# Passage into the feed-forward stage: order of the squares' sums, of two small groups of matmuls, and of the opening rows

### What does this kernel compute?

```python
x = x + gate1 * mix_out                              # residual
h2 = _rmsnorm(x, g_ffn) * (1.0 + scale2) + shift2    # x * rsqrt(mean(x*x) + EPS) * g, then modulated
up = jnp.einsum('bsd,df->bsf', h2, w_up)
up = _dwconv_centred(up, conv_w, conv_b)             # three taps along the tokens
act, lin = jnp.split(up, 2, axis=-1)
ffn = jnp.einsum('bsf,fd->bsd', jax.nn.gelu(act) * lin, w_down)
return x + gate2 * ffn
```

### What does the change do?

Five edits. On TensorE, the first half's statistics come after row block 3 of the second half's tail instead of 2, and its spread after block 5 instead of 3; the second half's statistics come after the fourth step of part 1 of set 0 instead of the first step of part 0 of set 1, and its spread after the third step of part 1 of set 1 instead of the first step of part 1 of set 0. The first rows of the second half go by whole rows in the order (0,0), (1,0), (1,1), (0,1) instead of two rows interleaved. On GpSimd, the second half's pair sums wait for the first half's diagonal. On VectorE the sums over the squares take blocks 6 and 7 before the pair 4+5, and those of the second half stand between the scalings of its pieces 5 to 7.

```diff
--- before.py
+++ after.py
@@ -732,9 +732,9 @@
                         for n in range(3):
                             ins = tail_pass(bank, d, 1, j, n, j == 0 and n == 0, j == 1 and n == 2)
                     ins.then_inc(full[slot_of(where, f"W{d}")].sem, 1)
-                    if d == 2:
+                    if d == 3:
                         statistics_of(mid, 0)
-                    if d == 3:
+                    if d == 5:
                         spread_mid(mid, 0)
 
             def statistics_of(mid, half):
@@ -778,10 +778,11 @@
                             pe.wait_ge(*b_lo.at(mid, part * KQ + k + 1))
                             for l in range(2):
                                 row(s, l, 0, w[l], *at_k, (2,), False, part == 1 and k == KQ - 1)
-                            if part == 0 and s == 1 and k == 0:
+                            if part == 1 and s == 0 and k == 3:
                                 statistics_of(mid, 1)
-                            if part == 1 and s == 0 and k == 0:
+                            if part == 1 and s == 1 and k == 2:
                                 spread_mid(mid, 1)
+
                 def second_half(s, l, part, w, k):
 
                     piece, low = ((6, hc_hi[seq][:, 5, :, :]), (2, hc_lo[seq][:, 2, :, :]))[part]
@@ -789,12 +790,12 @@
                     return row(s, l, 1, w, piece, low, k, (0, 1, 2), part == 0 and k == 0, part == 1 and k == KQ - 1)
 
                 pe.wait_ge(*mid_scaled.at(mid, 2 * KQ))
-                for s in range(2):
-                    w = [weight_piece(where, ("open", s, 2 * l)) for l in range(2)]
-                    for k, l in itertools.product(range(KQ), range(2)):
-                        if s == 0 and k == 0 and l == 1:
-                            pe.wait_ge(*mid_scaled.at(mid, 4 * KQ))
-                        second_half(s, l, 0, w[l], k)
+                for s, l in ((0, 0), (1, 0), (1, 1), (0, 1)):
+                    w = weight_piece(where, ("open", s, 2 * l))
+                    if (s, l) == (0, 1):
+                        pe.wait_ge(*mid_scaled.at(mid, 4 * KQ))
+                    for k in range(KQ):
+                        second_half(s, l, 0, w, k)
                 for s, l in itertools.product(range(2), range(2)):
                     w = weight_piece(where, ("open", s, 1 + 2 * l))
                     for k in range(KQ):
@@ -1615,6 +1616,8 @@
                 for q in range(4, 6):
                     piece_low(where, q)
                 for half in range(2):
+                    if half:
+                        pool.wait_ge(*diag_done.at(mid, 1))
                     for a, b in ((0, 1), (2, 3), (4, 5)):
                         pool.wait_ge(*sq_done.at(mid, KC * half + b + 1))
                         dst, other = (sq[seq][i][:, half_of(half)] for i in (a, b))
@@ -1693,14 +1696,14 @@
 
             def square_sum(mid, seq, half, n):
 
-                if n < 2:
-                    dve.wait_ge(*sum_low.at(mid, 3 * half + 2 + n))
+                if n in (0, 3):
+                    dve.wait_ge(*sum_low.at(mid, 3 * half + (2 if n == 0 else 3)))
                 else:
-                    dve.wait_ge(*sq_done.at(mid, KC * half + 5 + n))
+                    dve.wait_ge(*sq_done.at(mid, KC * half + 6 + n))
                 if n:
                     dve.wait_ge(*sum_all.at(mid, 4 * half + n))
                 dst = sq[seq][0][:, half_of(half)]
-                dve.tensor_tensor(dst, dst, sq[seq][(2, 4, 6, 7)[n]][:, half_of(half)], ALU.add).then_inc(sum_all.sem, 1)
+                dve.tensor_tensor(dst, dst, sq[seq][(2, 6, 7, 4)[n]][:, half_of(half)], ALU.add).then_inc(sum_all.sem, 1)
 
             def mean_square(mid, half):
 
@@ -2205,15 +2208,14 @@
                 b_low(mid, seq, 2)
                 tail_update(mid, seq, 1, 7)
                 b_low(mid, seq, 3)
-                square_sum(mid, seq, 1, 0)
                 scale_mid(mid, seq, 4)
-                for n in range(1, 4):
-                    square_sum(mid, seq, 1, n)
                 for n in range(5, 8):
                     scale_mid(mid, seq, n)
+                    square_sum(mid, seq, 1, n - 5)
                     b_low(mid, seq, n - 1)
+                square_sum(mid, seq, 1, 3)
+                b_low(mid, seq, 7)
                 mean_square(mid, 1)
-                b_low(mid, seq, 7)
                 diagonal(mid, (1,))
                 scale_mid(mid, seq, 8)
                 for n in range(9, 16):
```

### Where does the old version spend its time?

How to read it: one execution, slowest core, us unless ns; L and a number is a source line. 1 busy time by engine, 2 the same in 40 slices (tenths; PEclk the granted TensorE clock), 3 DMA queues, 4 the chain that set the end, 5 groups by cost and what they waited for, 6 DMA issues and landing times. The chain is left out here.

```text
span 2802.4 us, 31860 instructions
## 1 busy us (share of the span) xinstructions
PE 2733.0 (98%) x12703; PEld 2225.4 (79%) x12703; DVE 1767.0 (63%) x2196; ACT 831.9 (30%) x1089; POOL 1111.6 (40%) x704
## 2 busy tenths in 40 slices
PE   6999999999999999999989999999999999999998
PEld 4687788888778888888778888888877788888876
DVE  4553635545877777666766545373768776677766
ACT  5111111111543333333551111111136333333332
POOL 1212122222356666566421221222233666666662
PEclk8999999999999999999999999999999999999999
DMA  6403211120111121111231110202101111111211
GB/s 255 140 25 107 105 46 48 38 63 23 45 45 46 53 68 46 46 54 52 91 113 48 45 49 26 60 31 70 38 23 51 55 45 46 60 45 60 62 38 76
DMA packets 204756, 170.56 MB, mean 61 GB/s; under 512 B 8369, under 2 KB 181697, under 8 KB 201537
## 3 DMA queue, kind: packets, MB, share of 16 engines
q1 hardware_dynamic: 199713, 150.69, 17.2%
q10 hardware_dynamic: 4896, 17.83, 1.6%
HBM read 160.10 MB, written 8.39 MB: 60 GB/s over the span
## 5 line engine op out<-in xcount | busy, mean ns | idle before, releaser
L1565 POOL TENSOR_TENSOR f_w<-f_raw,f_w 128x512 fp32r<-128x512 f32 x376 | 544.0, 1460 | 533.0 <-ACT f_w L1205 532.3
L661 PE MATMUL ps<-hc_hi,f_w 128*128 128x512 f32 x2240 | 691.9, 390 | 1.5 <-DVE u_sb L1761 1.5
L1541 POOL TENSOR_TENSOR w_split<-w_raw,w_split 128x1024 fp32r<-128x1024 f32 x104 | 254.0, 2445 | 864.4 <-ACT w_split L1118 864.4
L625 PE MATMUL ps<-h_hi,w_split 128*128 128x512 f32 x1792 | 501.6, 395 | 0.0
L661 PEld LDWEIGHTS ps<-hc_hi,f_w 128*128 128x128 f32 x2240 | 418.6, 188 | 94.0 <-DVE u_sb L1761 6.4
L825 PE MATMUL ps<-a_split,f_w 128*128 128x512 f32 x1920 | 450.9, 392 | 11.7 <-DVE xT L1815 9.1
L825 PEld LDWEIGHTS ps<-a_split,f_w 128*128 128x128 f32 x1920 | 356.7, 188 | 99.8 <-DVE xT L1815 23.0
L661 PE MATMUL ps<-hc_lo,f_w 128*128 128x512 f32 x1120 | 435.8, 389 | 0.0
L625 PEld LDWEIGHTS ps<-h_hi,w_split 128*128 128x128 f32 x1792 | 332.6, 188 | 84.2 <-issue 17.6
L1205 ACT ACTIVATE f_w<-f_raw 128x512 fp32r<-128x512 f32 x376 | 226.1, 623 | 448.1 <-PE ps L825 207.5
L992 PE MATMUL ps<-w_split,h_hi 128*128 128x512 f32 x1024 | 319.0, 393 | 7.6 <-DVE h_lo L1680 5.5
(11 more groups left out here) (207 smaller groups left out, 3310.5 us busy)
## 6 DMA issues: line engine op xcount, KB each, us to landing
f_raw<-in_w_up SPq DMA_DIRECT2D x168, 256.0 KB, 3.2
w_raw<-in_w_in SPq DMA_DIRECT2D x56, 512.0 KB, 3.9
f_raw<-in_w_down SPq DMA_DIRECT2D x88, 256.0 KB, 3.2
ada_late<-in_w_ada SPq DMA_DIRECT2D x16, 1024.0 KB, 7.1
xin<-in_x ACTq DMA_DIRECT2D x16, 512.0 KB, 8.1
ada<-in_w_ada SPq DMA_DIRECT2D x8, 1024.0 KB, 8.9
w_raw<-in_w_in SPq DMA_DIRECT2D x64, 128.0 KB, 2.4
w_raw<-in_w_in SPq DMA_DIRECT2D x32, 256.0 KB, 3.1
```

Of the source, the lines that this page charges most:

```text
L625: ins = pe.matmul(ps[:, slot, b * HALF:(b + 1) * HALF], w[:, w_slot, col:col + P], a[:, k, b * HALF:(b + 1) * HALF], start=first and n == ...
L661: ins = pe.matmul(ps_row[:, half_of(PRODUCT_BANK[i])], a[:, cols], b, start=k == 0 and n == 0, stop=k == KQ - 1 and n == 2)
L1541: pool.tensor_tensor(w_lo[:, ws, :], w_raw[:, i % 2, :], w_hi[:, ws, :].bitcast(F32), ALU.subtract).then_inc(lo_done.sem, 1)
L1565: pool.tensor_tensor(piece_slot(q)[:, 1, :], piece_raw(q), piece_slot(q)[:, 0, :].bitcast(F32), ALU.subtract).then_inc(piece_lo.sem, 1)
```

### How long did it take before?

| what | us |
|---|---|
| median of 3 runs | 2797.4 (2797.4 to 2798.02) |
| the profiled execution: time, span | 2804.21, 2802.4 |
| PE busy | 2733.0 (98%) |
| DVE busy | 1767.0 (63%) |
| POOL busy | 1111.6 (40%) |
| ACT busy | 831.9 (30%) |
| PE waiting for DVE's sums at L746 (the small matmuls), whole span | 7.1, 4 times |
| PE waiting for DVE's diagonal at L752, whole span | 2.5, 2 times |
| granted PE clock from 738 to 745 us of the span | 0.52 |
| granted PE clock from 2080 to 2090, and from 2104 to 2113 us | 0.83, 0.81 |

### What was predicted before the run?

TensorE was taken to bound the kernel, idling for VectorE at the passage. The first sequence gains 0.7 us and the second loses 1.6, in sum 0.9 us more: 2798.3 us, range 2791 to 2804.

### Faster or slower?

About level: a run takes 0.19% more time than it did.

The changed kernel takes 2803.61 us (median of 16 runs, 2801.46 to 2805.75), the kernel before 2797.69 us (16 runs, 2794.97 to 2800.44). The ratio is 1.0019, 95% interval 1.0013 to 1.0026: by the ratio slower by 5.3 us, with 3.6 to 7.3 us in the interval (the two medians lie 5.9 us apart).

A forecast was written before the change was run, and what follows sets the result against it.

The forecast's parts named there:

- The direction and the figure: Whole kernel: 0.9 us slower, 2798.3 us; chances 0.2 faster by over 0.2%, 0.64 within 0.2%, 0.16 slower.
- The small matmuls fill the idles: TensorE at the passage: small matmuls moved back fill its idles for VectorE, 3.8 us for the sums in the first sequence.
- The opening rows begin 0.6 us earlier: Start of the second half's opening rows: only 0.6 us earlier, as the diagonal no longer shares its time with GpSimd.
- The second spread comes 21.4 us after the opening starts: Second spread at step 15 of the opening: 15 x 1.36 plus 1.0 us for statistics; before, 18.4 and 16.1 us.
- Product 0 starts 29.8 us behind the spread, and TensorE waits for the taps: Behind the spread: VectorE busy without a break, 27.2 us plus 2.6 of taps; TensorE reaches product 0 earlier and waits.
- the chain has 3.1 us of slack: Spread to product 0, formerly 32.9 us: 3.1 us of slack against a spread 2.4 and 4.7 us later.
- The strongest way to a slower end: Half-idle rows behind the late spread lower the clock, some 2.6 us per sequence: about 2804 us; chance of slower 0.16.

### Why the prediction missed most of the cost

The main cause of the measured outcome is the later place, in TensorE's list, of the second half's spread (the two small matmuls that lay the inverse roots over the partitions) and of the statistics that it needs. On the spread hangs a chain through VectorE, ScalarE and GpSimd. It leads to the taps for which product 0 (the first product behind the opening rows) waits, and on to `a_low`, the low part of set 1's gated activations, for which TensorE waits in its first down block (the product with `w_down`). From the spread to the end of that block it is 75.3 us. With the spread moved from step 15 to step 13 of the sixteen steps of the opening rows (a step is six matmuls), its statistics from step 12 to 9, and the rest of the change kept, the kernel took 2797.3 us instead of 2803.6 us. With the late place and its row order alone, without the new tail and the new sums, the kernel before slowed by 8.1 us (ratio 1.0029, 1.0018 to 1.0039).

- *The direction and the figure.* Forecast was 2798.3 us, 0.9 us slower, most likely within 0.2%, in a range of 2791 to 2804 us. Measured is 2803.6 us, 5.3 us slower (0.13% to 0.26%). The direction held, and the likeliest size was too small by 4.4 us. The time lies 0.4 us inside the end of the range, and the interval of the measured difference reaches over 0.2%: that the range and the 0.2% held is in part luck.
- *The small matmuls fill the idles.* TensorE's wait for the sums fell from 3.8 to 0.9 us in the first passage, and as forecast the tail's last blocks then waited for VectorE's updates, 2.0 us. With the waits that came at the end of the chain, TensorE waits as long as before, 8.5 us before and 8.7 us after from 690 to 830 us.
- *The opening rows begin 0.6 us earlier.* On the mean of the two passages they begin 0.5 us earlier after the tail's start (the tail is the run of matmuls at L706 ahead of them), but as 0.6 us later in the first and 1.6 us earlier in the second. The diagonal did take 0.69 us in place of 1.75; whether this is what won the 0.5 us isn't shown, as the same stretch took between 29.0 and 31.1 us in kernels that leave the tail unchanged. The difference goes with the clock: the mean granted clock from 716 to 729 us is 0.87 in the changed kernel and 1.00 before, and from 2080 to 2090 us 0.99 and 0.83.
- *The second spread comes 21.4 us after the opening starts.* Measured 21.38 us in both passages.
- *Product 0 starts 29.8 us behind the spread, and TensorE waits for the taps.* Measured 29.78 and 29.77 us, with waits of 1.1 and 1.2 us. VectorE isn't busy without a break behind the spread, as the forecast has it (before, 23.7 of the 26.7 us from 748.2 to 774.9 us; in between it waits for ScalarE), but the length of the chain was read rightly. Product 0 stands 0.5 us later after the tail's start in each passage, together 1.0 us; forecast were -0.7 and +1.6, together 0.9.
- *The step that failed: "the chain has 3.1 us of slack", with the sum closed at product 0.* The slack was read where the chain passes first, not where it ends. Behind the taps of set 0 come those of set 1 and a_low, and for a_low TensorE had waited already in the kernel before, 1.2 us at the first down block. In the changed kernel that wait is 2.2 us, and from product 0 to the end of the down block TensorE takes 45.5 us where it took 43.9. This adds 1.6 us in each sequence, 3.2 us in all, to the 1.0 us at product 0: 4.2 us from the tail to the end of the down block, counted over both passages. Measured at this end the slack was 1.5 us in place of 3.1.
- *The strongest way to a slower end, a clock that falls again at the half-idle rows and costs 2.6 us in each sequence.* The clock did fall there (granted clock 0.87 from 745 to 758 us), and the total came near the 2804 us named, but not by this. With the first half's small matmuls put back and the rest of the change kept, the granted clock was 1.00 there; product 0 still came 29.8 us behind the spread, TensorE waited 1.5 us for the taps in place of 1.1, and the kernel took 2802.9 us. What the clock took was time in which TensorE would have waited.

The 1.5 us of slack can be read from the traces. Before the change, spread to end took 76.8 us, after it 75.3, in both passages. ScalarE's high part of the third t_sum (a sum of pieces for the later products) was released by TensorE's rows before, and by VectorE's sum after, as the idle time in brackets tells. Two further stops follow: ScalarE's rounding of a weight piece, which waits for GpSimd's difference of two raw weight pieces, and VectorE's a_low of set 1. First the kernel before, then the changed one:

```profile
772.65 1.92 ACT L1428 ACTIVATE hc_hi<-h_full 128x2048 fp32r<-128x2048 f32 x1 [4.70 <-PE ps L765]
...
779.08 1.16 ACT L1205 ACTIVATE f_w<-f_raw 128x512 fp32r<-128x512 f32 x2 [1.80 <-POOL f_raw L1579]
...
800.36 1.23 DVE L1798 TENSOR_TENSOR a_split<-cv,a_split 128x1024 fp32r<-128x1024 f32 x1 [1.13 <-ACT a_split L1276]
```

```profile
768.80 1.92 ACT L1429 ACTIVATE hc_hi<-h_full 128x2048 fp32r<-128x2048 f32 x1 [2.54 <-DVE h_full L1733]
...
775.89 1.16 ACT L1206 ACTIVATE f_w<-f_raw 128x512 fp32r<-128x512 f32 x2 [2.46 <-POOL f_raw L1580]
...
797.17 1.23 DVE L1801 TENSOR_TENSOR a_split<-cv,a_split 128x1024 fp32r<-128x1024 f32 x1 [1.12 <-ACT a_split L1277]
```

The high part starts 25.0 us behind the spread before and 22.8 us after: 2.2 us won. From there to the rounding it is 6.4 and 7.1 us: 0.7 us lost, as a GpSimd operation on the way took 1.98 us beside one of VectorE's where it took 1.30 before. From the rounding to the end of a_low it is 22.5 us in both. So of the 3.6 and 3.7 us by which the spread is later after the tail's start, 1.5 are won back, and 2.1 and 2.2 are paid.

### What carries over to other kernels?

A small operation that feeds a long chain is not free to move to where it fills a gap: its place sets when the chain starts. Follow that chain to the last instruction for which the bounding engine waits and take the slack there; a stop on the way that looks 3 us early says nothing if a later stop is already waited for; here the last one had 1.5 us. The chain can run through work that takes nothing from it, as here through GpSimd's work on the weights, for which ScalarE's list waits ahead of the activations. And when one part of a change delays such a chain and others win time, time the parts apart: here the late spread with its row order cost 8.1 us alone, and the first half's new places with GpSimd's wait won 2.8 us alone. Take such a pair apart as well: with the places put back and the wait kept, the changed kernel lost nothing.

### What did the runs show of the hardware?

VectorE and GpSimd hold each other up on operations with both inputs in SBUF. The diagonal's rows by line, the kernel before, then the changed one (min/median/max ns of the instructions of each kind):

```profile
L1664 DVE TENSOR_TENSOR diag<-cst,rstd x4: 682/684/693, 30.4 to 1406.8; 128x512 f32<-128x512 f32 x4
L1664 DVE TENSOR_TENSOR diag_mid<-cst,rstd x4: 1747/1771/1790, 720.6 to 2111.6; 128x512 f32<-128x512 f32 x4
```

```profile
L1667 DVE TENSOR_TENSOR diag_mid<-cst,rstd x4: 691/1234/1775, 715.6 to 2112.1; 128x512 f32<-128x512 f32 x4
```

The same operation takes 684 ns elsewhere in the kernel, about 1770 ns at the passage with a GpSimd operation beside it, and 691 ns at the first halves of the passage once GpSimd waits for it; the second halves, where it doesn't, keep 1.77 us. The Trainium skill, "SBUF — State Buffer", section "Who interferes with whom", says that a VectorE instruction with two SBUF inputs contends with a GpSimd instruction that reads SBUF; the trace agrees, with 1.1 us lost on a 0.7 us operation. The other side showed when two operations of VectorE's list were swapped in the changed kernel, the third t_sum ahead of the first one's low part: work made earlier on ScalarE brought GpSimd's work forward onto VectorE's, and both stretched, 2.28 to 3.37 us and 1.27 to 3.14 us. The kernel took 2804.3 us, no less than without the swap.
